# Decoder block on eight cores: stage barriers turned into dependencies of new tiles, K projection pipelined, sum of squares in bf16

## What was changed

`barrier()` no longer makes the engines wait. It keeps a snapshot of all semaphore values (the epoch), and every tile created later starts with that snapshot as its readers, so that its first writer waits for all of it; operations on tiles that were there before (weights, `UT`, PSUM banks) wait only for what they themselves depend on. K projection of the main tokens gets a head and a tail and two scratch buffers. In the SSD gate the squares are written in bf16 and summed over partitions by a bf16 ones matrix.

```diff
--- before.py
+++ after.py
@@ -47,6 +47,7 @@
         for e in ENGINES:
             self._mksem("E_" + e)
         self.n_dsem = 0
+        self.epoch = []
         self.dram = T("dram")
 
     def _mksem(self, key):
@@ -57,6 +58,7 @@
 
     def tile(self, name, dma=False):
         t = T(name)
+        t.readers = list(self.epoch)
         if dma:
             t.dsem = self._mksem("D%d" % self.n_dsem)
             self.n_dsem += 1
@@ -136,12 +138,14 @@
             self.waited[eng][k] = v
             self.ops[eng].append(([(k, v)], None, None))
 
-    def barrier(self):
+    def barrier(self, hard=False):
         snap = dict(self.semval)
-        for e in ENGINES:
-            for k, v in snap.items():
-                if v > 0 and k != "E_" + e:
-                    self.wait_on(e, (k, v))
+        self.epoch = [(k, v) for k, v in snap.items() if v > 0]
+        if hard:
+            for e in ENGINES:
+                for k, v in snap.items():
+                    if v > 0 and k != "E_" + e:
+                        self.wait_on(e, (k, v))
 
     def emit(self):
         nc = self.nc
@@ -389,7 +393,7 @@
         def stop_here(tag):
             PH.append((tag, sum(1 for o in P.ops["pe"] if o[1] is not None)))
             if stop_after == tag:
-                P.barrier()
+                P.barrier(hard=True)
                 raise _Stop()
 
         try:
@@ -509,8 +513,9 @@
             for b in range(24):
                 P.I("pool", "memset", [], [t_halo[b]], ap=halo[:, b, :], constant=0.0)
 
-            def k_proj(tiles_mode, cosT, sinT, t_trig, scr, t_scr):
+            def k_proj(tiles_mode, cosT, sinT, t_trig, scr, t_scr, scrs=None):
                 wk, t_wk = acquire("w_in", 0, KC, OFF_K, OFF_K + 256)
+                kunits = []
                 for kvh in range(4):
                     if tiles_mode == "halo":
                         pb, tb = bank("acc")
@@ -522,14 +527,39 @@
                         rope_evac(pb, tb, KTd[:, kvh, 0:128], [t_KT[0]], 128, cosT[:, 0:128], sinT[:, 0:128], t_trig, scr, t_scr)
                     else:
                         for tg in range(NG):
-                            pb, tb = bank("acc")
-                            for k in range(KC):
-                                for half in range(2):
-                                    P.I("pe", "matmul", [t_wk] + tg_tiles(t_UT, tg), [tb], inc=(k == KC - 1 and half == 1),
-                                        out=pb[half * 64:(half + 1) * 64, 0:MW], lhsT=wk[:, k, kvh * 64:(kvh + 1) * 64],
-                                        rhs=UT[:, k, tg * MW:(tg + 1) * MW], start=(k == 0), stop=(k == KC - 1))
-                            rope_evac(pb, tb, KTd[:, kvh, 128 + tg * MW:128 + (tg + 1) * MW], t_KT[1 + tg * TPG:1 + (tg + 1) * TPG], MW,
-                                      cosT[:, tg * MW:(tg + 1) * MW], sinT[:, tg * MW:(tg + 1) * MW], t_trig, scr, t_scr)
+                            kunits.append((kvh, tg))
+                if tiles_mode != "halo":
+                    kst = {}
+
+                    def k_head(u):
+                        kvh, tg = kunits[u]
+                        pb, tb = bank("acc")
+                        for k in range(KC):
+                            for half in range(2):
+                                P.I("pe", "matmul", [t_wk] + tg_tiles(t_UT, tg), [tb], inc=(k == KC - 1 and half == 1),
+                                    out=pb[half * 64:(half + 1) * 64, 0:MW], lhsT=wk[:, k, kvh * 64:(kvh + 1) * 64],
+                                    rhs=UT[:, k, tg * MW:(tg + 1) * MW], start=(k == 0), stop=(k == KC - 1))
+                        sc_, tsc_ = scrs[u % 2]
+                        P.I("act", "activation", [tb], [tsc_], out=sc_[0][:, 0:MW], in_=pb[:, 0:MW], func=AF.Copy)
+                        kst[u] = (pb, tb)
+
+                    def k_tail(u):
+                        kvh, tg = kunits[u]
+                        pb, tb = kst.pop(u)
+                        (qb, r1, r2), tsc_ = scrs[u % 2]
+                        pb2, tb2 = bank("aux")
+                        cosv, sinv = cosT[:, tg * MW:(tg + 1) * MW], sinT[:, tg * MW:(tg + 1) * MW]
+                        P.I("pe", "matmul", [tsc_, t_cb], [tb2], out=pb2[:, 0:MW], lhsT=rotmb, rhs=qb[:, 0:MW], start=True, stop=True)
+                        P.I("dve", "tensor_tensor", [tb, t_trig], [tsc_], out=r1[:, 0:MW], in0=pb[:, 0:MW], in1=cosv, op=ALU.mult)
+                        P.I("dve", "tensor_tensor", [tb2, t_trig], [tsc_], out=r2[:, 0:MW], in0=pb2[:, 0:MW], in1=sinv, op=ALU.mult)
+                        P.I("dve", "tensor_tensor", [tsc_], t_KT[1 + tg * TPG:1 + (tg + 1) * TPG], out=KTd[:, kvh, 128 + tg * MW:128 + (tg + 1) * MW],
+                            in0=r1[:, 0:MW], in1=r2[:, 0:MW], op=ALU.add)
+
+                    k_head(0)
+                    for u in range(len(kunits)):
+                        if u + 1 < len(kunits):
+                            k_head(u + 1)
+                        k_tail(u)
 
             def v_proj(tiles_mode):
                 wv, t_wv = acquire("w_in", 0, KC, OFF_V, OFF_V + 256)
@@ -789,6 +819,9 @@
 
             scr = (A.alloc([128, MW], BF16), A.alloc([128, MW], F32), A.alloc([128, MW], F32))
             t_scr = P.tile("scr2")
+            scr2 = (A.alloc([128, MW], BF16), A.alloc([128, MW], F32), A.alloc([128, MW], F32))
+            t_scr2 = P.tile("scr3")
+            scrs = [(scr, t_scr), (scr2, t_scr2)]
             QT = A.alloc([128, 8, TK], BF16)
             t_QT = P.tiles("QT", NT)
             norm_from_dram(x_d, "gmix")
@@ -798,12 +831,9 @@
             sinT = A.alloc([128, TK], F32)
             t_trig = P.tile("trig")
             trig_tables(128, TK, cosT, sinT, t_trig)
-            k_proj("main", cosT, sinT, t_trig, scr, t_scr)
+            k_proj("main", cosT, sinT, t_trig, scr, t_scr, scrs)
             v_proj("main")
             stop_here("kvmain")
-            scr2 = (A.alloc([128, MW], BF16), A.alloc([128, MW], F32), A.alloc([128, MW], F32))
-            t_scr2 = P.tile("scr3")
-            scrs = [(scr, t_scr), (scr2, t_scr2)]
             qunits = [(pc, cb, tg) for pc in range(4) for cb in range(2) for tg in range(NG)]
             qst = {}
 
@@ -946,7 +976,7 @@
 
             szb = [A.alloc([128, MW], F32) for _ in range(2)]
             vb = [A.alloc([128, MW], F32) for _ in range(2)]
-            sqb = [A.alloc([128, MW], F32) for _ in range(2)]
+            sqb = [A.alloc([128, MW], BF16) for _ in range(2)]
             t_szb = P.tiles("sz", 2)
             t_vb = P.tiles("vb", 2)
             t_sqb = P.tiles("sq", 2)
@@ -977,7 +1007,7 @@
                 P.I("act", "activation", [t_vb[s]], [t_sqb[s]], out=sqb[s], in_=vb[s], func=AF.Square)
                 P.I("act", "activation", [t_vb[s], t_cst], [t_XBX[fb][tg]], out=yv, in_=vb[s], func=AF.Copy, scale=C("gssd", fb, fb + 1))
                 pbs, tbs = ssq_banks[tg]
-                P.I("pe", "matmul", [t_sqb[s], t_cst], [tbs], inc=(fb == 15), out=pbs[:, 0:MW], lhsT=C("ones"), rhs=sqb[s], start=(fb == 0), stop=(fb == 15))
+                P.I("pe", "matmul", [t_sqb[s], t_cb], [tbs], inc=(fb == 15), out=pbs[:, 0:MW], lhsT=onesb, rhs=sqb[s], start=(fb == 0), stop=(fb == 15))
 
             z_proj(0)
             z_silu(0)
```

## The computation

```python
def reference(x, p, positions, ...):      # D 2048, 4 x 2048 tokens, depth 1
    u = rmsnorm(x, g_mix)
    q, k, v, z, xbc, dt_raw, g_a, g_s = split(u @ w_in)
    q, k = rope(q, positions), rope(k, positions)
    out_a = sliding_window_sink_attention(q, k, v, sinks) @ w_attn_br
    xs, bm, cm = split(silu(causal_depthwise_conv(xbc, conv_w, conv_b)))
    y = ssd_chunked(xs, softplus(dt_raw + dt_bias), -exp(a_log), bm, cm) + d_skip * xs
    y = rmsnorm(y * silu(z), g_ssd)
    out_s = y @ w_ssd_br
    h = x + (sigmoid(g_a) * out_a + sigmoid(g_s) * out_s) @ w_o
    f = rmsnorm(h, g_ffn)
    h = h + (silu(f @ w_gate) * (f @ w_up)) @ w_down
    h = h + sigmoid(rmsnorm(h, g_ple) @ w_ple_gate) * (p @ w_ple_proj)
    return rmsnorm(h, g_final)
```

## Where the time went without the edit

| | before |
|---|---|
| time, median of 3 (range) | 3016.62 us (3016.17 to 3018.79) |
| profiled execution: time / span of its slowest core | 3011.97 us / 3010.5 us |
| TensorE matmul busy | 2467.6 us (82%) |
| TensorE weight load busy | 1280.1 us (43%) |
| ScalarE busy | 1244.3 us (41%) |
| VectorE busy | 1160.4 us (39%) |
| GpSimd busy | 345.7 us (11%) |
| TensorE idle before its matmuls | 490.8 us |
| mean granted TensorE clock, slowest core | 0.901 |

### Profiler output for the unedited kernel

The page is one execution under the profiler, slowest core; times in us unless marked ns, Lnnn a source line. Parts: engine busy times, 40 slices in busy tenths (PEclk is TensorE's granted clock), DMA queues, the critical chain, the costliest instruction groups (busy, mean ns, idle before and its releaser), DMA issues.

```text
span 3010.5 us, 38705 instructions; the slowest of 8 cores (2994.6 to 3010.5 us)
## 1 busy us (share of the span) xinstructions
PE 2467.6 (82%) x13724; PEld 1280.1 (43%) x13724; DVE 1160.4 (39%) x1683; ACT 1244.3 (41%) x1372; POOL 345.7 (11%) x460
## 2 busy tenths in 40 slices
PE   1797359449976679899999878999999999995792
PEld 1444224234432234344444764444444444443571
DVE  3376444866778851111111221121303121215224
ACT  5554522785644445433333144323232333325333
POOL 0023100001258850010111000000000000000000
PEclk9997589569988789999999988999999999997896
DMA  4552322005500023254454724454444445431333
GB/s 146 176 163 90 116 67 81 1 11 159 166 29 1 1 73 124 70 165 151 145 168 131 245 73 138 142 161 147 153 155 147 161 141 166 140 126 46 109 127 126
DMA packets 299996, 356.65 MB, mean 118 GB/s; under 512 B 7456, under 2 KB 272800, under 8 KB 295584
## 3 DMA queue, kind: packets, MB, share of 16 engines
q1 hardware_dynamic: 299808, 354.18, 36.3%
HBM read 345.78 MB, written 8.39 MB: 118 GB/s over the span
## 4 chain that ended last, share of the span: by engine, by line
PE 63%; DVE 17%; issue 8%; ACT 6%; DMA 4%; POOL 1%; DVEq 1%; SPq 0%; ACTq 0%; POOLq 0%
PE pb L114 63%; DVE arena L114 17%; ACT arena L114 6%; POOL arena L114 1%; DMA arena<-w_o 1%; DMA arena<-w_in 1%; DMA arena<-x 1%; DVEq L152 1%; ACT L114 0%; DMA arena<-p 0%; DMA arena<-cst 0%; SPq L129 0%; DMA arena<-g_final 0%; ACTq L152 0%; DMA arena<-pos 0%
## 5 line engine op out<-in xcount | busy, mean ns | idle before, releaser
L114 PE MATMUL pb<-arena 128*128 128x512 bf16 (+7 forms) x13724 | 2467.6, 349 | 490.8 <-ACT arena L114 236.4
L114 PEld LDWEIGHTS pb<-arena 128*128 128x128 bf16 (+3 forms) x13724 | 1280.1, 106 | 1678.0 <-issue 659.9
L114 ACT ACTIVATE arena<-arena 128x512 bf16<-128x512 f32 (+7 forms) x611 | 893.2, 1474 | 899.5 <-PE pb L114 573.1
L114 DVE TENSOR_TENSOR arena<-pb,arena 128x512 f32<-128x512 f32 (+3 forms) x714 | 511.5, 721 | 1380.6 <-PE pb L114 1333.0
L114 ACT ACTIVATE arena<-pb 128x512 f32<-128x512 f32 (+6 forms) x573 | 327.2, 585 | 770.3 <-PE pb L114 708.4
L114 POOL TENSOR_TENSOR arena<-arena 128x512 f32<-128x512 f32 (+3 forms) x256 | 277.6, 1107 | 557.9 <-ACT arena L114 499.4
L114 DVE TENSOR_TENSOR arena<-arena 128x512 bf16<-128x512 bf16 (+7 forms) x323 | 253.9, 804 | 188.6 <-ACT arena L114 168.6
L114 DVE SCALAR_TENSOR_TENSOR arena<-arena 128x512 f32<-128x512 f32 (+4 forms) x288 | 224.7, 780 | 32.3 <-DVE arena L114 2.4
L114 POOL COPY arena<-arena 128x3 f32<-128x3 f32 x176 | 67.1, 385 | 731.1 <-ACT arena L114 697.0
L114 DVE TENSOR_SCALAR arena<-arena 128x512 f32<-128x512 f32 (+4 forms) x116 | 54.4, 471 | 54.7 <-ACT arena L114 52.3
L114 DVE TENSOR_TENSOR arena<-arena,pb 128x512 f32<-128x512 f32 (+1 forms) x96 | 63.0, 684 | 25.6 <-POOL arena L114 15.9
(11 more groups left out here) (2 smaller groups left out, 0.2 us busy)
## 6 DMA issues: line engine op xcount, KB each, us to landing
arena<-w_in SPq DMA_DIRECT2D x56, 2048.0 KB, 8.7
arena<-w_gate SPq DMA_DIRECT2D x22, 2048.0 KB, 9.6
arena<-w_up SPq DMA_DIRECT2D x22, 2048.0 KB, 9.9
arena<-w_down SPq DMA_DIRECT2D x20, 2048.0 KB, 9.1
arena<-x SPq DMA_DIRECT2D x16, 1024.0 KB, 7.4
arena<-w_ssd_br SPq DMA_DIRECT2D x8, 2048.0 KB, 8.2
arena<-w_o SPq DMA_DIRECT2D x8, 2048.0 KB, 10.1
arena<-w_ple_gate SPq DMA_DIRECT2D x8, 2048.0 KB, 8.4
```

What stands on the lines that cost most here:

```text
L114: return self.op(eng, lambda e, name=name, kw=kw: getattr(e, name)(**kw), reads, writes, inc)
```

## Measured

Run time went down by 1.5%.

| | before | after |
|---|---|---|
| time, median | 3016.61 us (10 runs) | 2968.76 us (9 runs) |
| ratio after / before, 95% interval | | 0.9845 [0.9834, 0.9856] |
| profiled execution: span of the slowest core | 3010.5 us | 2964.7 us (core 0) |
| span and mean granted clock of core 5 | 3010.5 us, 0.901 | 2958.9 us, 0.906 |

The medians differ by 47.9 us; by the ratio the kernel became 1.55% faster, 46.8 us with an interval of 43 to 50. The readings are taken on core 5 in every kernel: it was the slowest core before, and its matmul records are complete.

What follows compares the result with a forecast made beforehand. The prediction took TensorE's chain, mostly streaming bf16 matmuls, as the bound. Savings of 10 + 17 + 14 + 8 = 49 us were to give 2967 us, range 2952 to 2986.

Steps and rivals of the forecast that it cites:

- K projection, forecast 10 us: K projection: a second unit (about 4 us) fits into the 29 us sine-table wait and seven 0.9 us waits go, 10 us.
- SSD gate, forecast 17 us net: SSD gate: bf16 sum-of-squares matmuls save 0.68 us each, 32 times, 22 us; waits behind the weight cast take 5 back.
- The two barriers, forecast 14 us: Edges into gate and merge: TensorE's waits of 6.42 and 8.39 us go, covered by four free PSUM banks, 14 us.
- The other edges, forecast 8 us: FFN edge gives back its 2.17 us wait; edges around attention, convolution and scan an estimated 6 together; 8 us.
- What was to stay: Norms, x and p loads, each stage's first evacuation, and W_o waiting for weights behind the loads of x gain nothing.
- The way to a slower kernel: Whole kernel: fuller TensorE gets mean clock 0.88 instead of 0.90, costing about 56 us, about 3024 us; slower given 0.02.

## Afterwards

### Why the prediction was right, and where two errors cancelled

The main cause is three separate savings of TensorE's own time, and each was seen alone. With the bf16 sum of squares alone the gate's stretch lost 15 us (kernel 0.9937 of the time before), with the K pipeline alone K projection lost 9.6 us (0.9956), and with the soft barriers alone the stages lost 22 us, 16 of them at two edges (0.9913). In the changed kernel the stage medians of four cores add up to 45 us, of 47.9 us between the medians (46.8 by the ratio); 2967 us had been forecast and 2968.8 came. That the sum hit within 2 us is partly luck: of its four terms one was too large by 2 us, one too small by 2, and one, of 8 us, can't be seen in the total.

- **K projection, forecast 10 us: right.** One more unit ahead of the sine tables and seven evacuation waits of 0.9 us removed were to give 10; the stretch fell from 36.3 to 27.0 us on the core shown, and by 9.7 us in the median of four. Six of the waits went, and the seventh shrank from 1.01 to 0.69 us.
- **SSD gate, forecast 17 us net: a little too much.** The reading was 0.68 us less for each of 32 float32 matmuls, less the wait that grows where ScalarE's weight cast delays the square. The run with this part alone shows four units in 14.84 us where they took 17.48, 0.66 each, and the wait before the square sum going from 0.60 to 1.25 us. The growth came eight times and not seven, since the last sum of the stage waits for its square too (1.61 to 2.25 us). 32 x 0.66 - 8 x 0.65 = 15.9, and 15 was measured. The float32 matmul's 0.90 us against 0.217 for bf16 is a factor of 4.1. The Trainium skill, page "FP8 and Floating Point Precision", TensorE Precision Notes, says that a true FP32 product takes four passes through the array; the trace agrees.
- **The two barriers, forecast 14 us: 16 measured, by two errors that cancelled.** The forecast took off the waits of 6.42 us into the gate and 8.39 into the merge whole, since four free PSUM banks let TensorE run ahead while VectorE finishes. That step failed at the gate. TensorE's program puts the sum of unit 0 behind the matmuls of unit 1, that sum needs the first SiLU, and the SiLU writes a new tile and so waits for the whole epoch. The SiLU ran only after VectorE's last work of the scan and a table load of 1.28 us, so TensorE ran two units early and then stood 3.06 us. What was left out on the other side is the restart: after both idle stretches TensorE ran at the lower clock, 18 matmuls in 6.13 us where 3.9 are due into the merge, and 32 in 8.92 where 6.9 are due into the gate. So the merge gave 8.4 + 2.2 us (10.7 measured), and the gate's entry 6.4 + 2.0 - 3.1 = 5.3 (4.7 to 6.3 with the soft barriers alone on cores 1, 3, 5 and 7). Where the clock fell again in the new wait, the gate gave less: 2.6 to 4.8 us on the other four cores, and in the changed kernel 1.7 us less on the core shown.
- **The other edges, forecast 8 us: not to be seen in the total.** Locally the FFN's edge gave 2.8, attention 1.1 and the dt stage 1.8 us. But the changed kernel with hard barriers at every edge except those into the gate and into the merge took 2970.3 us, the same within its interval. The 2 us that the FFN edge waits did come back there, but they are less than what other stages vary by: W_o alone differs by several us from core to core in every kernel. That these edges shorten the kernel is not shown.
- **What was to stay, stayed.** The norms, the x and p loads, and W_o behind its loads gained nothing clear. The way to a slower kernel, a fuller TensorE granted less clock, did not happen: the mean granted clock went from 0.901 to 0.906 on the core shown.

### What to carry to other kernels

Before a barrier is softened, read from the trace which engine waits at it and whether the next instructions in its program order need what the barrier protects; the gain ends at the first one that does, here the sum behind two units (3.06 us of waiting left of 6.42). Add to the wait the slow matmuls that follow an idle TensorE, which the row of waits doesn't show. Soften first the barriers with a long wait of the limiting engine: here two edges gave all of the barriers' gain that could be seen in the kernel's time.

### What the runs showed of the hardware that was not expected

An idle stretch of TensorE costs more than its length. On the core shown, after 8.39 us idle the granted clock was 0.64 in the next 6 us, mostly the 1.2 GHz level, and then 1.00; after 6.42 us idle, the gate's first 32 matmuls took 8.92 us instead of the 6.9 that 0.217 us each would give. After the change the merge began there at a granted clock of 1.00. The Trainium skill, page "TensorE: Matmul & The Clock Gate", Part 1, describes a gate that holds the array at half its clock by default and that activity releases; the trace agrees, at about 2 us for each of the two restarts.

Shorter waits did the same on some cores and not on others. Behind the wait of 3.06 us that was left at the gate, the same 51 matmuls took 11.17 us on three cores, 12.8 on three and 14.07 on two; behind a wait of 2.25 us two of the eight cores began the merge at a granted clock of about 0.5. A stretch read on one core alone thus doesn't give the price of a wait.

The float32 sum of squares shows in the profile as two matmul records for each instruction, 64 for 32:

```profile
L114 PE MATMUL pb<-arena 128*128 128x512 f32 x64 | 33.4, 603 | 6.0 <-ACT arena L114 6.0
```

Two records of 603 ns are 1.21 us, and the sum costs 0.90 us, so a mean by form does not give its cost; the length of a whole weight block with and without it does.
